# One PSUM bank for all attention outputs, and a score ring of four banks throughout, in an eight-core hybrid decoder block

### What does this kernel compute?

```python
def moba_attention(q, k, v, rel_table):      # per head, blocks of 256 tokens
    ...
    gate = jnp.where(jnp.arange(NB) < cur, einsum('bhqd,bhnd->bhqn', qc, kmean), -jnp.inf)
    _, sel = lax.top_k(gate, 3)              # three past blocks for each query
    ...
    logits = jnp.concatenate([lo, lp], axis=-1)   # own block (causal) and the chosen blocks, with bias
    p = jax.nn.softmax(logits, axis=-1)
    return einsum('bhqs,bhsd->bhqd', p_own, vo) + einsum('bhqjs,bhqjsd->bhqd', p_past, vs)

h = rmsnorm(x, attn_norm_g)
proj = h @ w_in
y_hg = hgrn2_mix(hq, hf, hi, hg, ...) @ w_branch_hg        # gated linear recurrence
y_at = moba_attention(qh, kh, vh, rel_bias_table) @ w_branch_attn
x = x + (gates[0] * y_hg + gates[1] * y_at) @ w_out
x = x + (silu(h2 @ w_ffn_gate) * (h2 @ w_ffn_up)) @ w_ffn_down
```

### What does the change do?

The outputs of all query blocks accumulate in bank 3, where they alternated between banks 3 and 4. So the first `pv` of each query block but a head's first waits for the evacuation of the block directly before, where it waited for the one before that. Bank 4 is in the ring for every user: score products, transposes and norms too, where these had three banks.

```diff
@@ -372,7 +372,7 @@
-    users, FOUR = [], set()
+    users = []
@@ -385,15 +385,12 @@
             users.append((kind, 20 * h_ + x_))
-            if x_ >= 3:
-                FOUR.add(users[-1])
...
     RB, LAST, seen = {}, {}, {0: None, 1: None, 2: None, 4: None}
     for i_, u_ in enumerate(users):
-        banks = [k_ for k_ in seen if k_ < 3 or u_ in FOUR]
-        RB[u_] = min(banks, key=lambda k_: (users.index(seen[k_]) if seen[k_] else -1, k_))
+        RB[u_] = min(seen, key=lambda k_: (users.index(seen[k_]) if seen[k_] else -1, k_))
@@ -469,7 +466,7 @@  def sums(n)
             if n >= 12 and n % 12 == 0:
-                pe.wait_ge(S["a_tm"], 8 * (n // 12) - 1)
+                pe.wait_ge(S["a_tm"], 8 * (n // 12))
@@ -515,9 +512,9 @@  def pv(h, ui)
-            O = PS[3 + s_ % 2]
-            if n == 0 and s_ >= 2:
-                pe.wait_ge(S["a_tm"], gs - 1)
+            O = PS[3]
+            if n == 0 and s_ >= 1:
+                pe.wait_ge(S["a_tm"], gs)
@@ -900,7 +897,7 @@  def evac(gs)
-            O = PS[3 + gs % 2][:, 0:260].rearrange("p (i d) -> p i d", d=130)
+            O = PS[3][:, 0:260].rearrange("p (i d) -> p i d", d=130)
```

### What does the profiler show before the change?

One profiled execution on the slowest core, in us unless ns is written; L12 is line 12 of the kernel. 1 busy time (PEld: TensorE's weight loads), 2 busy tenths in 40 slices (PEclk: granted clock), 3 DMA queues, 4 the chain that ended last, 5 costly groups with the idle time before them and its releaser, 6 DMA issues.

```text
span 1948.0 us, 45426 instructions; the slowest of 8 cores (1940.6 to 1948.0 us)
## 1 busy us (share of the span) xinstructions
PE 1792.1 (92%) x15232; PEld 1135.3 (58%) x15232; DVE 1100.9 (57%) x2692; ACT 1035.8 (53%) x2012; POOL 443.6 (23%) x662
## 2 busy tenths in 40 slices
PE   5668998998999989999989988999999999999999
PEld 3446767767767767677667674444444444444444
DVE  3567868868679668687697693111154433333111
ACT  5877877878778768687777783111133111111000
POOL 4322322322223223123222222332231111110000
PEclk9889999999999999999999998999999999999999
DMA  9313303214224023033033225332196775430333
GB/s 249 109 45 61 65 4 72 52 21 71 36 37 80 11 53 73 2 68 58 15 68 45 29 68 87 43 37 29 22 246 165 85 84 59 44 33 12 109 112 105
DMA packets 135231, 129.67 MB, mean 67 GB/s; under 512 B 70144, under 2 KB 108128, under 8 KB 135008
## 3 DMA queue, kind: packets, MB, share of 16 engines
q0 software_dynamic: 79472, 42.48, 17.8%
q1 hardware_dynamic: 55536, 84.30, 16.4%
HBM read 152.19 MB, written 17.02 MB: 87 GB/s over the span
## 4 chain that ended last, share of the span: by engine, by line
PE 69%; DVE 11%; issue 7%; ACT 6%; DMA 4%; POOL 3%; DVEq 1%; SPq 0%; ACTq 0%; POOLq 0%
PE ps L1394 8%; PE ps L1418 8%; PE ps L1399 8%; PE ps L458 6%; PE ps L483 5%; PE ps L596 4%; PE ps L650 3%; PE ps L1217 3%; PE ps L536 3%; PE ps L1221 3%; PE ps L1230 3%; PE ps L1225 3%; PE ps L464 2%; DVE arena L884 2%; PE ps L674 2%
## 5 line engine op out<-in xcount | busy, mean ns | idle before, releaser
L726 ACT ACTIVATE arena<-ps 128x512 bf16<-128x512 f32 (+1 forms) x560 | 307.7, 590 | 64.2 <-PE ps L511 42.9
L536 PE MATMUL ps<-arena 128*128 128x129 bf16 x2240 | 219.9, 222 | 3.1 <-DVE arena L897 1.5
L884 DVE TENSOR_TENSOR arena<-arena 128x512 bf16<-128x512 bf16 x480 | 202.3, 445 | 25.6 <-DMA arena<-mask_d 20.5
L507 PE MATMUL ps<-arena 128*128 128x256 bf16 x576 | 156.6, 273 | 41.3 <-DVE attT L914 21.2
L1428 ACT ACTIVATE arena<-ps 128x512 f32<-128x512 f32 x88 | 52.4, 597 | 247.5 <-PE ps L1394 247.5
L536 PEld LDWEIGHTS ps<-arena 128*128 128x128 bf16 x2240 | 170.1, 99 | 23.1 <-issue 7.0
L1090 POOL TENSOR_SCALAR arena<-arena 128x128 bf16<-128x128 f32 x256 | 107.6, 437 | 289.4 <-DVE arena L977 247.1
L1394 PE MATMUL ps<-hT,arena 128*128 128x512 bf16 x704 | 167.8, 381 | 3.3 <-DVE ohgT L1439 3.3
L1399 PE MATMUL ps<-hT,arena 128*128 128x512 bf16 x704 | 166.3, 379 | 0.0
L1095 POOL TENSOR_TENSOR arena<-arena 128x512 f32<-128x512 f32 x64 | 96.1, 1502 | 244.6 <-DVE arena L996 244.6
L1435 DVE SCALAR_TENSOR_TENSOR arena<-arena,ps 128x512 f32<-128x512 f32 x88 | 60.5, 688 | 153.9 <-ACT arena L1428 153.9
(11 more groups left out here) (186 smaller groups left out, 3455.4 us busy)
## 6 DMA issues: line engine op xcount, KB each, us to landing
arena<-mask_d SPq DMA_DIRECT2D x240, 128.0 KB, 3.7
arena<-w_in POOLq DMA_DIRECT2D x72, 256.0 KB, 6.6
attT<-x_seq SPq DMA_DIRECT2D x16, 512.0 KB, 5.4
ohgT<-x_seq SPq DMA_DIRECT2D x16, 512.0 KB, 5.6
hT<-x_seq SPq DMA_DIRECT2D x16, 512.0 KB, 10.5
out<-hT SPq DMA_DIRECT2D x16, 512.0 KB, 9.0
hT<-out SPq DMA_DIRECT2D x32, 256.0 KB, 2.9
out<-hT SPq DMA_DIRECT2D x32, 256.0 KB, 2.0
```

Of the source, the lines that this page charges most:

```text
L507: pe.matmul(PS[bank][:, 0:256], ka, QT[:, q0:q0 + 256], start=True, stop=True)
L536: mm = pe.matmul(O[:, qi * 130:qi * 130 + 129], P[:, c:c + 128], Vaug[:, 2 * n + r_, 0:129], start=(n == 0 and r_ == 0 and qi == 0), stop= ...
L726: act.activation(out=PT[u % 6][:, 0:w], in_=PS[RB[("u", u)]][:, 0:w], func=AF.Exp).then_inc(S["a_exp"], 1)
L884: dve.tensor_tensor(out=P, in0=P, in1=mask_in[:, c % NCHUNK, i % 2, :].unsqueeze(1).broadcast_to([128, 2, 256]), op=ALU.mult).then_inc(S[" ...
```

### What were the times without the change?

| | before |
|---|---|
| time, median of 3 (lowest to highest) | 1948.22 us (1946.61 to 1950.25) |
| profiled execution: its span, slowest core | 1948.0 us |
| PE busy, whole span | 1792.1 us (92%) |
| DVE / ACT / POOL busy, whole span | 1100.9 / 1035.8 / 443.6 us |
| PE busy in 400 to 1200 us, of 800 | 731.15 us |
| DVE / ACT busy in 400 to 1200 us, of 800 | 598.56 / 610.94 us |
| granted TensorE clock, dies 0 and 1 | 0.982, 0.983 |

### What happened to the run time?

The kernel now needs 2.3% more time.

| | before | after |
|---|---|---|
| time, median (lowest to highest) | 1947.41 us (1946.33 to 1950.25) | 1993.23 us (1991.83 to 1994.06) |
| ratio, 95% interval | | 1.0231 (1.0219 to 1.0243) |
| span of the slowest core | 1948.0 us | 1992.2 us |
| PE busy / idle in it | 1792.1 / 155.9 us | 1799.8 / 192.4 us |
| granted clock, dies 0 and 1 | 0.982, 0.983 | 0.974, 0.973 |

The change made the kernel 45.8 us slower. Idle is the span less the busy time. The slowest core was core 2 before and core 7 after. The numbers of before are measured anew beside the changed kernel.

What follows compares the result with a forecast made beforehand. PE was taken to set the pace in the attention and recurrence stage. Boundary waits of 45 us less 11, 8 and 4 us gave +22 us, so 1970 us, between 1953 and 1992 us.

Steps and rivals of the forecast that it cites:

- PE sets the pace where the change acts, so its waits move the end: Attention and recurrence stage: PE busy 731 of 800 us, DVE and ACT about 600; delays to PE mostly move the end.
- 56 boundaries, each with a new wait: Between two query blocks of a head, 7 per head: the next block's first product waits for the evacuation.
- A mean wait of 0.8 us, 45 us in all: At the 56 block boundaries PE stands 0.8 us on average, estimated from examples of 0.7 and 1.7 us: 45 us.
- 19 us of the score products' waits go (11 and 8): Ring-bank waits: 11 us for the exponential go, and 8 of 21.2 us for the copy after the transpose.
- 4 us given back as PE later finds its inputs ready: After the boundary stalls, PE finds its other inputs ready, which takes back 4 us of the added wait.
- The way to the other side that was named: Recurrence work hides most evacuations: stalls average 0.25 us, 14 us against 19 saved, about 1943 us; faster by over 0.2%: 0.04.

### Why the change made the kernel slower, and what of the prediction held

The main cause is the wait for the one output bank. The first product with V of each query block but a head's first has to wait until DVE has divided and copied out the block before it (the evacuation: a reciprocal and a multiplication). PE stood for this 85.4 us in 54 waits, mean 1.58 us. With the shared bank alone, and the ring of the score products left as it was, the kernel took 2007.7 us against 1949.15 us. With the evacuation put one item earlier in DVE's program order in the changed kernel, and nothing else touched, it took 1963.0 us instead of 1993.2 us.

A boundary between two blocks in the changed kernel's timeline (start, length in us): the block's last product L533, DVE's two operations L902 and L904, and the next product:

```profile
731.95 0.53 PE L533 MATMUL ps<-arena 128*128 128x129 bf16 x3
...
732.59 0.17 DVE L902 RECIPROCAL arena<-ps 128x2 f32<-128x2 f32 x1 [1.09 <-PE ps L533]
...
732.87 0.42 DVE L904 TENSOR_TENSOR arena<-ps,arena 128x256 bf16<-128x256 f32 x1
...
733.55 0.39 PE L533 MATMUL ps<-arena 128*128 128x129 bf16 x4 [0.36 <-DVE arena L904]
```

Here the hand-over is as short as it gets: DVE was idle and began 0.11 us after the last product, and product to product took 1.07 us. PE put other work in between and lost 0.36 us. At the average boundary DVE began after 1.39 us.

The prediction, step by step:

- **PE sets the pace where the change acts, so its waits move the end.** This held. From the slowest core before to the slowest after, PE's idle time rose from 155.9 to 192.4 us and the span by 44.2 us.
- **56 boundaries, each with a new wait.** This held: 54 were seen.
- **A mean wait of 0.8 us, 45 us in all.** This is the step that failed. It measured 1.58 us at each of the 54, 85.4 us in all. Two examples, 0.7 and 1.7 us, were read and the estimate was put near the lower one, on the argument that recurrence work mostly lies between the two products. The trace of before says otherwise. Over its 56 boundaries the reciprocal began a mean of 1.49 us after the last product, the evacuation took 0.69 us, and PE started its next product after 0.89 us. With the 0.26 us that pass after the evacuation before the next product starts, 1.49 + 0.69 + 0.26 − 0.89 is 1.55 us, or 87 us for 56 boundaries. The 0.26 us after the evacuation, left out of both examples, are 15 us of that alone.
- **19 us of the score products' waits go (11 and 8).** The 11 us for the exponential were right: 0.3 us were left. The waits for the copy after the transpose went altogether, 21.2 us and not 8, and with smaller ones the score products' waits fell by 38.8 us, from 41.3 to 2.5 us. Half of this isn't the fourth bank's doing: with the score ring left at three banks and the output bank shared, they had already fallen to 20.8 us. What the fourth bank is worth by the time is 14 us.
- **4 us given back as PE later finds its inputs ready.** This was too small: PE's other waits fell by 10 us, as 85.4 − 38.8 − 10.1 = 36.5 us is the rise of PE's idle time.
- **The clock.** The prediction had no term for it. PE's busy time for the same instructions rose by 7.7 us between the two slowest cores (1792.1 to 1799.8 us), and by 0 to 11 us where each core is set against itself. The granted clock fell from 0.982 to 0.974 on die 0 and from 0.983 to 0.973 on die 1.

The sum was 22 us and the measurement 45.8 us: 40 us too little for the stalls, 20 us too little for the score waits, 6 us too little for what PE's other waits give back, and 8 us of clock left out give 40 − 20 − 6 + 8 = 22 us, nearly the 24 us that are missing. The way to the other side that was named, recurrence work that hides the evacuation at most boundaries and leaves a mean wait of 0.25 us, was far off. In the slowest core before there was not one of the 56 boundaries where the evacuation had ended when the next product started. And even with the first product moved one unit later on PE the waits fell only to 67.3 us and the time to 1977.1 us.

The Trainium skill says in "Perfetto Trace Analysis", section "Matmuls", that independent matmul groups should rotate through different PSUM banks, so that the evacuation of one overlaps with the matmuls of the next. The traces agree: with two banks the list of PE's waits has none of a product with V for the evacuation, with one bank they are 85.4 us.

What stays open: how the fourth bank's 14 us divide between idle time and clock. By the medians of the dies in the two profiled executions they are 8 and 9 us, the rest is the slowest core alone. In the slowest cores PE's idle time is the same with it (192.4 us) and without it (191.9 us), and the difference is in busy time (1799.8 and 1813.8 us); in core 1 it is 187.0 against 194.1 us idle and 1800.5 against 1803.5 us busy. A fourth ring bank beside two output banks was not tried, as the recurrence has the other three banks.

### What carries over to other kernels?

When two accumulators become one, price the hand-over as last write to first read on the other engine, plus that engine's operations, plus the time back, less the work that the first engine has in between. Take the first of these from all boundaries of the trace, since it is mostly the place in the other engine's queue: here 1.4 us for an evacuation of 0.7 us. If a bank has to be shared, put its evacuation at the first place in the program order of the other engine where it can run; that gave 30 of 46 us back here and nothing in the kernel with two banks.

### What did the runs show of the hardware?

A stall of PE can have a price after it ends. In the changed kernel PE waited 2.35 us for the recurrence at the start of a head (core 7). The rows are stretches of 4 us around it: start and end, length, the busy time of PE first and then that of PEld, DVE, ACT and POOL, and behind these the granted clock (1.00 in the first row), ahead of the two columns on DMA.

```profile
720.00:724.00 4.00, 3.10 (x47) 2.31 (x45) 2.39 (x6) 2.59 (x5) 0.72 (x1) 1.00 0.46 78
724.00:728.00 4.00, 2.33 (x24) 1.33 (x21) 3.35 (x22) 3.83 (x8) 0.04 (x1) 1.00 0.02 4
728.00:732.00 4.00, 3.16 (x23) 2.60 (x24) 3.39 (x10) 1.33 (x3) 2.10 (x5) 0.63 0.22 33
732.00:736.00 4.00, 3.64 (x46) 3.21 (x45) 0.81 (x4) 2.73 (x8) 1.26 (x1) 0.94 0.31 43
```

The same matmul of the score product (L508) before the fall, in it and after it, with the recurrence's product that waited (L662):

```profile
726.22 0.27 PE L508 MATMUL ps<-arena 128*128 128x256 bf16 x1
728.84 0.86 PE L662 MATMUL ps<-hT,arena 128*128 128x256 bf16 x4 [2.35 <-DVE arena L974]
...
731.74 0.42 PE L508 MATMUL ps<-arena 128*128 128x256 bf16 x1
...
732.91 0.27 PE L508 MATMUL ps<-arena 128*128 128x256 bf16 x1
```

PE had been idle since 726.5, and the same matmul took 0.42 us at 731.74 instead of 0.27 us; between 728 and 732 us the clock was at 0.63 of 2.4 GHz on average, thus at 1.2 GHz for much of it. The Trainium skill names these two levels in "TensorE: Matmul & The Clock Gate", section "What's actually happening"; the rows agree.

The waits for the evacuation do this too, but not each of them. In the same core, between 170 and 1190 us, there are 14 stretches in which at least five matmuls took over 1.3 times the median of their shape, against 4 in the slowest core before. 13 of the 14 came right behind a wait for the evacuation of 1.6 to 3.9 us. Of the 29 waits for the evacuation of 1.6 us and more, 16 were not followed by slow matmuls, one of 3.22 us among them. The stretch behind a wait of 3.87 us, and the one behind that of 3.22 us:

```profile
176.60:179.30 2.70, 2.70 (x19) 2.17 (x20) 2.60 (x10) 0.60 (x1) 0.00 (x0) 0.50 0.06 13
591.00:594.00 3.00, 2.96 (x41) 2.52 (x41) 2.10 (x8) 2.10 (x5) 0.00 (x0) 1.00 0.43 128
```

So the length of the wait alone does not decide it. Counted in each of the eight cores, such stretches are 3 to 5 before, 5 to 7 with the evacuation earlier, 9 to 12 with the first product later, 8 to 15 with the shared bank alone, and 10 to 15 with the change.

Over the whole kernel the granted clock is lower where PE is idle for longer. The medians of the dies, with PE's idle time as the median of the cores, are 0.982 and 0.983 before (155.5 us), 0.979 on both with the evacuation earlier (168.8 us), 0.976 and 0.977 with the first product later (179.0 us), 0.975 and 0.974 with the shared bank alone (193.8 us), and 0.974 and 0.973 with the change (190.7 us); the last two are nearly alike in both. It is with this fall that the 7.7 us of PE's added busy time go.
